# A hybrid decoder layer on eight cores: who computes one tap of a four-tap causal convolution

### Which function is being tuned?

```python
def causal_conv(xc, buf, w):           # CONV_W = 4
    t = xc.shape[1]
    full = jnp.concatenate([buf.astype(jnp.float32), xc], axis=1)
    out = full[:, 0:t] * w[0]
    for i in range(1, CONV_W):
        out = out + full[:, i:i + t] * w[i]
    return jax.nn.silu(out), full[:, t:]
...
    qkv, conv_new = causal_conv(qkv, conv_buf, gdn_conv_w.astype(f32))
    gq, gk, gv = jnp.split(qkv, [GDN_QK, 2 * GDN_QK], axis=-1)
```

### What was edited?

The tap of the present token is the first to be written into `CACC`. ACT forms it with one more activation (a copy with a scale per channel) that reads the same PSUM bank as its copy into `CIN`, ahead of that copy. It waits for `CACC` to be free: for the first four groups of a block, until DVE's last rope step of rk is done, since `CACC` and the rope's scratch are the same memory; otherwise until its own SiLU of four groups back is done. DVE's tensor_scalar goes, and its three scalar_tensor_tensor operations take the taps 0, 1 and 2, the first of them after both of ACT's activations.

```diff
@@ act_conv
             E.wait_ge("mm", (blk, "qkv", cc))
+            if cc < 4:
+                E.wait_ge("rope", (blk, "rk", 3))
+            else:
+                E.wait_ge("qkv", (blk, cc - 4))
+            E.e.activation(out=CACC[cc % 4][:], in_=pb(K.bank((blk, "qkv", cc)), TB), func=AF.Copy, scale=cw[:, 72 + cc:73 + cc]).then_inc(*K.to("ctap", (blk, cc)))
             E.e.activation(out=CIN[cc % 8][:, 3:3 + TB], in_=pb(K.bank((blk, "qkv", cc)), TB), func=AF.Copy).then_inc(*K.to("cin", (blk, "qkv", cc)))
@@ dve_proj
                         E.wait_ge("cin", (blk, "qkv", cc))
-                        if cc >= 4:
-                            E.wait_ge("qkv", (blk, cc - 4))
-                        E.e.tensor_scalar(out=CACC[r][:], in0=CIN[cc % 8][:, 0:TB], scalar1=cw[:, cc:cc + 1], scalar2=None, op0=ALU.mult).then_inc(*K.to("conv", (blk, cc, 0)))
-                        for i in range(1, 4):
-                            E.wait_ge("conv", (blk, cc, i - 1))
+                        E.wait_ge("ctap", (blk, cc))
+                        for i in range(3):
+                            if i:
+                                E.wait_ge("conv", (blk, cc, i))
                             E.e.scalar_tensor_tensor(out=CACC[r][:], in0=CIN[cc % 8][:, i:i + TB], scalar=cw[:, i * 24 + cc:i * 24 + cc + 1], in1=CACC[r][:],
-                                                     op0=ALU.mult, op1=ALU.add).then_inc(*K.to("conv", (blk, cc, i)))
+                                                     op0=ALU.mult, op1=ALU.add).then_inc(*K.to("conv", (blk, cc, i + 1)))
```

### What does the profiler show before the change?

One profiled execution on the slowest core, in us unless ns is written; L12 is line 12 of the kernel. 1 busy time (PEld: TensorE's weight loads), 2 busy tenths in 40 slices (PEclk: granted clock), 3 DMA queues, 4 the chain that ended last, 5 costly groups with the idle time before them and its releaser, 6 DMA issues.

```text
span 2950.4 us, 57253 instructions; the slowest of 8 cores (2921.3 to 2950.4 us)
## 1 busy us (share of the span) xinstructions
PE 2101.3 (71%) x19157; PEld 1743.7 (59%) x19157; DVE 1714.6 (58%) x3570; ACT 1306.1 (44%) x3007; POOL 153.0 (5%) x281
## 2 busy tenths in 40 slices
PE   3755554676576969676867777776877696778677
PEld 2544444465465758565756666665756585657566
DVE  1434454654447665676567656666667656765632
ACT  1334464344423554365444553355336443654321
POOL 1110000000000000010001000000001000100000
PEclk8886666798897999788979898888988897889889
DMA  9896898297974726593558536772668165825445
GB/s 181 200 224 147 184 191 211 91 219 177 140 220 153 251 81 202 181 296 126 169 178 264 187 113 207 226 239 77 213 207 286 58 219 178 288 99 179 167 141 176
DMA packets 147402, 541.92 MB, mean 184 GB/s; under 512 B 18944, under 2 KB 21200, under 8 KB 146240
## 3 DMA queue, kind: packets, MB, share of 16 engines
q1 hardware_dynamic: 117648, 412.06, 42.0%
q0 software_dynamic: 29472, 126.19, 20.6%
HBM read 541.78 MB, written 75.83 MB: 209 GB/s over the span
## 4 chain that ended last, share of the span: by engine, by line
PE 44%; DVE 22%; DMA 15%; issue 10%; ACT 8%; DVEq 1%; SPq 0%; ACTq 0%; POOL 0%; POOLq 0%
PE PS L425 22%; DMA wslot<-scr 5%; PE PS L434 5%; PE PS L2043 4%; DVE tmpA_p L1313 3%; DMA wslot<-w_in 2%; DMA XF_p<-sgdn 2%; DMA scr<-wslot 2%; PE PS L1572 1%; PE PS L832 1%; DVE hnT_p L409 1%; PE PS L1573 1%; DVE XF_p L1000 1%; ACT xn_p L385 1%; DVE tmpA_p L1310 1%
## 5 line engine op out<-in xcount | busy, mean ns | idle before, releaser
L425 PE MATMUL PS<-hnT_p,wslot 128*128 128x256 bf16 x7424 | 960.9, 293 | 156.3 <-DMA wslot<-scr 53.2
L425 PEld LDWEIGHTS PS<-hnT_p,wslot 128*128 128x128 bf16 x7424 | 765.1, 105 | 308.7 <-issue 176.3
L1313 DVE SCALAR_TENSOR_TENSOR tmpA_p<-CIN_p,CF,tmpA_p 128x256 f32<-128x256 f32 x576 | 279.0, 484 | 62.5 <-DVE tmpA_p L1313 1.9
L2152 DVE TENSOR_TENSOR FA_p<-tmpA_p,PS 128x256 bf16<-128x256 f32 x176 | 72.9, 418 | 186.6 <-PE PS L425 121.2
L2043 PE MATMUL PS<-wslot,FA_p 128*128 128x256 bf16 x1408 | 163.5, 273 | 9.1 <-DVE FA_p L2152 6.9
L1572 PE MATMUL PS<-WA_p,WB_p 128*128 128x128 bf16 (+1 forms) x512 | 107.5, 266 | 74.6 <-ACT WA_p L1676 35.3
L2043 PEld LDWEIGHTS PS<-wslot,FA_p 128*128 128x128 bf16 x1408 | 136.0, 98 | 27.3 <-issue 11.9
L417 PE MATMUL PS<-CB,xn_p 128*128 128x128 bf16 x400 | 39.6, 276 | 137.3 <-DVE xn_p L400 137.2
L434 PE MATMUL PS<-wslot,FA_p 128*128 128x256 bf16 x1024 | 124.7, 273 | 14.6 <-DVE FA_p L1927 11.0
L2097 ACT ACTIVATE tmpA_p<-PS 128x256 f32<-128x256 f32 x176 | 66.5, 382 | 143.8 <-PE PS L425 143.2
L1261 ACT ACTIVATE QKVB_p<-tmpA_p 128x256 bf16<-128x256 f32 x192 | 79.6, 415 | 96.6 <-DVE tmpA_p L1313 95.0
(11 more groups left out here) (433 smaller groups left out, 4430.9 us busy)
## 6 DMA issues: line engine op xcount, KB each, us to landing
wslot<-scr SPq DMA_DIRECT2D x652, 512.0 KB, 4.9
wslot<-w_in POOLq DMA_DIRECT2D x36, 512.0 KB, 15.9
scr<-wslot SPq DMA_DIRECT2D x36, 512.0 KB, 11.6
XF_p<-cmk POOLq DMA_DIRECT2D x16, 1024.0 KB, 6.4
wslot<-scr SPq DMA_DIRECT2D x32, 384.0 KB, 5.0
ORX_p<-xp POOLq DMA_DIRECT2D x8, 1024.0 KB, 6.5
XF_p<-xp POOLq DMA_DIRECT2D x8, 1024.0 KB, 6.3
yp<-XF_p POOLq DMA_DIRECT2D x8, 1024.0 KB, 8.5
```

What stands on the lines that cost most here:

```text
L425: ins = E.e.matmul(pb(b, ntok), lhsT=wv(t, k, ncols, j * 128, 128), rhs=src[:, k * ntok:(k + 1) * ntok], start=(k == 0), stop=(k == nk - 1))
L1313: E.e.scalar_tensor_tensor(out=CACC[r][:], in0=CIN[cc % 8][:, i:i + TB], scalar=cw[:, i * 24 + cc:i * 24 + cc + 1], in1=CACC[r][:], op0=AL ...
L2152: E.e.tensor_tensor(out=P.FA[:, c * P.tb:(c + 1) * P.tb], in0=P.tmpA[c % 4][:], in1=pb(K.bank(key), P.tb), op=ALU.mult).then_inc(*K.to("ff ...
```

### How long did it take before?

| | before |
|---|---|
| time, median of 2 runs | 2958.65 us (2953.3 to 2964.0) |
| the profiled execution, its own time | 2952.19 us |
| its span, slowest core | 2950.4 us |
| PE / DVE / ACT busy | 2101.3 / 1714.6 / 1306.1 us |
| mean granted TensorE clock, cores | 0.838 to 0.844 |
| DVE first tap, L1310 | 192 of 349 ns, 67.0 us |
| DVE other three taps, L1313 | 576 of 484 ns, 279.0 us |
| ACT copy out of PSUM, L1250 | 192, median 367 ns |
| ACT SiLU of the result, L1261 | 192 of 415 ns, 79.6 us |
| chain that ended last, by engine | PE 44%, DVE 22%, DMA 15%, issue 10%, ACT 8% |

### What was expected?

The prediction took DVE to set the pace in the qkv tiles, with PE close behind. Gains of 15 us (three blocks) and 25 us (five blocks) make 40, less 5 for the clock: 2923 us, range 2885 to 2960.

### What happened to the run time?

Run time stayed within half a per cent, down by 0.28%.

The changed kernel takes 2947.07 us (median of 43 runs) against 2957.14 us (median of 42 runs) for the kernel before. The ratio is 0.9972 with a 95% interval of 0.9961 to 0.9983: a small gain, clear of the noise, of about 8 us (0.0028 x 2957). The profiled execution took 2941.12 us, with a span of 2939.6 us.

A forecast was written before the change was run, and what follows sets the result against it.

The forecast's parts named there:

- DVE sets the pace through the qkv tiles: Qkv tiles: DVE was said to be the limit, so 192 groups at 0.45 us would give 86 us while that lasts.
- In the three blocks without sample work the gain is 5 us each: Blocks without sample work: PE close behind DVE allows 6 us a block at most, 5 with ACT's later copies, 15 together.
- The 3.5 us forecast for PE: Blocks without sample work: PE's estimated time for two qkv and two gate groups, 32 matmuls, against DVE's 4.06 us.
- In the five blocks with sample work 5 us each remain: Blocks with sample work: of the 10.8 us DVE could give per block, some 5 us would be left, 25 us together.
- The two reasons named: Blocks with sample work: DMA engines at a share of 0.89 and ACT at 40.57 of 58 us would limit the gain.
- ACT's added activation takes 0.37 us and fits into its waits: Every channel group: ACT's extra activation was put at 0.37 us, like its copy, and would fit into ACT's waits.
- The rival, in which ACT becomes the pace: K groups: ACT's SiLU, square, tap and copy in a row take over 2.1 us a group, time 2985 us; no chance given.
- 5 us off for the clock: Denser matmuls at a granted clock already at 0.85 would take 5 us off the summed gain of 40 us.

### Why was the prediction wrong?

The prediction was 2923 us, a gain of 35 us; the gain was 8 us. Its direction was right and the measured 2947 us lie inside its range of 2885 to 2960 us, but the size was off by a factor of four. What follows judges its steps; a channel group is 128 channels of the convolution, 24 of them in each of 8 blocks of tokens.

**The main cause.** The four taps on DVE were on the chain of waits, but other work stood within a few us of them. With three of DVE's four operations of every channel group taken out, some 290 us of DVE time, the kernel got only 26 us faster (ratio 0.9912). The change took out 86 us of DVE time (192 groups of 0.45 us from one operation's start to the next), and most of it turned into waits: in blocks 4 to 7 DVE gained 10.8 us a block and waited 8.1 us longer for ACT's copies out of PSUM (3.8 to 11.9 us). The largest single hold that the runs found is a load: in ACT's fixed order the later copies stand behind the conversion of the sample sequences' memory values, which hadn't landed, and ACT's idle time for it rose from 1.9 to 3.8 us a block. With these loads left out for 15 of the 16 sequences the change brings about 21 us instead of 8 (0.9927 against 0.9999 for the two kernels without them), while the kernel before gains nothing from leaving them out. But the load explains only some 2 of the 8.1 us of new waits (11.9 fell to 9.6 us without it), and leaving out ACT's tap too takes another 2 (7.6 us). During the rest ACT was busy with its own SiLU, gate tiles and copies; which of these would have to move, no run shows.

**"DVE sets the pace through the qkv tiles."** Right as a reading of one stretch, too large as a price. In the chain of waits through the qkv tiles of block 6 the taps had 27% and 8%. Such a share says which work ended last, not how far behind the next one is. With one DVE operation left, about 36 us a block less DVE work, the last gate tile of a block came earlier by 3.3 us in block 0, 0.5 in block 1, 5.0 in block 2 and 6.3 in blocks 4 to 7.

**"In the three blocks without sample work the gain is 5 us each."** This step failed for two of three: 15 forecast, 6.1 measured at the last tap, and no gain in sum over the whole blocks (-2.0, -2.1 and 3.5 us). Block 2 gave 5.6 us at the last tap and then ran at PE's pace, as forecast: a pair of channel groups went from 4.06 to 3.49 us. The 3.5 us forecast for PE came out right, though not from its own figures: 32 matmuls of 0.104 us make 3.3 us, and they took 0.110 us each. Blocks 0 and 1 gave -0.3 and 0.8 us. DVE already idled 64.8 of 113.4 us and 26.9 of 68.4 us there before the change, and PE idled 39.2 and 16.6 us for its weight loads, so DVE set no pace; the stretch was judged from block 2 alone, where DVE idled 9.7 of 51.1 us and PE never for weights.

**"In the five blocks with sample work 5 us each remain."** This is the term that was mis-sized the most in us: 25 forecast, 12.2 measured at the last tap (1.3, 3.1, 2.2, 2.0 and 3.6 us), 10.4 at the last gate and 7.8 over the whole blocks. The two reasons named, DMA engines at 0.89 and a loaded ACT, point at the right engines, but nothing in the forecast names the late load. Neither was priced: the load of the values took 2.4 us a block at the last tap, and ACT's tap about 1 us (65.8 against 65.0 us with and without it; 63.4 against 62.2 without the loads), which is less than the cores differ among each other.

**"ACT's added activation takes 0.37 us and fits into its waits."** It took 0.46 us (median 458 ns), and added by itself to the kernel before it cost between nothing and 9 us (ratio 1.0012, 0.9993 to 1.0030). Beside the relieved DVE it may have cost 5 us (0.9972 with it, 0.9954 without it, with intervals that overlap): ACT's waits for the taps, into which it was to fit, were what the change itself removed (12.5 to 2.0 us a block). The rival, in which ACT becomes the pace and the time ends at 2985 us, did not come about.

**"5 us off for the clock."** Over the whole kernel the clock cost nothing. The mean granted clock of a core was 0.838 to 0.844 before and 0.841 to 0.846 after. In the stretches from the first copy to the last gate tile the time at half clock (1.2 GHz) fell from 199 to 177 us, and between the last gate tile and the next block's first copy, or the end, it stayed at 705 us (medians over the cores). Only block 2 shows, behind its last gate tile, what was meant. Core 4 of the kernel before and then of the kernel after, from the first copy to the last gate tile and from there to the next block (PE, PEld, DVE, ACT and POOL busy, granted clock, DMA share, GB/s):

```profile
941.00:994.30 53.30, 50.88 (x455) 44.39 (x454) 43.02 (x99) 35.07 (x106) 0.00 (x0) 0.95 0.78 257
994.30:1215.00 220.70, 165.58 (x1557) 136.37 (x1555) 137.61 (x258) 96.71 (x194) 9.49 (x17) 0.88 0.48 157
```

```profile
956.60:1003.80 47.20, 47.20 (x446) 42.20 (x445) 34.89 (x74) 42.39 (x129) 0.00 (x0) 1.00 0.86 287
1003.80:1226.30 222.50, 167.63 (x1559) 137.86 (x1557) 137.60 (x258) 96.84 (x195) 9.48 (x17) 0.88 0.48 156
```

The first stretch became 6.1 us shorter with PE busy without a break at a granted clock of 1.00 (2.4 GHz). The rest of the block became 1.8 us longer: the same matmuls took 2.05 us more of busy time, while DVE's and ACT's hardly changed, and in the rest of block 2 a core was at half clock for 56.3 us after and 51.2 us before (medians over the cores; on core 4 itself 54.6 and 51.2). Of the 7.2 us that were given back between the last gates and the next blocks (14.4 - 7.2), block 2 has 1.8. For the other 5 us or so the runs show no cause; it stays open.

### What carries over to other kernels?

Before an engine's saving is multiplied by the number of its operations, ask how far behind the next engine is, and in every stage: a stage in which the relieved engine already idles gives nothing, and elsewhere the gain ends where the next one's time begins. A cheap way to learn it is a run that takes nearly all of the work in question away: here 290 us less of DVE time gave 26 us, a ceiling for every lighter version of the same work, as long as loads and program order stay. And where engines with fixed program orders hand work to each other, a load that was nearly in time for the slow kernel is later for the fast one: leaving it out was worth nothing before the change and about 13 us after it. Here the load was issued 3.5 us after its buffers were free (2198.42 and 2201.88 us in block 6), since in GpSimd's order another load stood ahead that waited for DVE. Whether an earlier issue would bring those 13 us, no run has tried.

### What did the runs show of the hardware?

Two activations of ACT with the same shapes, PSUM to SBUF, 128x256 in float32, differ by their scale. Lines of the copy with a scale per partition, and of the plain copy behind it, in the kernel after (min/median/max in ns):

```profile
L1254 ACT ACTIVATE tmpA_p<-PS,CF x192: 449/458/496, 114.6 to 2570.3; 128x256 f32<-128x256 f32 x192
```

```profile
L1255 ACT ACTIVATE CIN_p<-PS x192: 357/376/414, 115.0 to 2570.7; 128x256 f32<-128x256 f32 x192
```

The one that reads its scale from a column in SBUF takes 458 ns, the plain one 376 ns (367 ns in the kernel before). The Trainium skill, "ScalarE: Activation LUTs", section "What ACT_TABLE_LOAD costs", says that each operand given as one value per partition adds about 93 ns. By that rule the tap is dearer than the copy whatever its size; the trace agrees, with 82 ns. The two overlap: in block 2 of core 0 a tap of 0.46 us starts at 978.68 us and the copy behind it at 979.04, 0.36 us later.
